# Two expert stages with new starts and ends, and two FFNs whose up projections take tiles that are not yet normed

## The diff under test

FFNs: while the mixer's last tiles are being added up, each residual tile is multiplied by the norm's gain alone and split in high and low (`raw_vector`, `raw_scalar`, `raw_low_vector`); the up projections take these tiles, and VectorE multiplies each result by the root as it takes it from its bank (`normed`). ScalarE now does the first tap, VectorE the other two. The order of VectorE's program is the root's product of tile m, the subtraction for the next chunk, the taps of tile m-1. The second up chunk is rounded in pieces before the FFN starts, and the mixer's squares are closed inside the first up chunk.

Experts: the opening of the sums goes behind the first gather and uses rounded zeros; VectorE copies the gathered rows before it finishes the weights and tables; the next stage's first chunk is fetched by the expert stage itself, into slot 0, and two of its pieces are rounded ahead of the squares. The loop for experts with more than 64 tokens, which these inputs do not enter, is made shorter. The dilated attention has the same additions as the Mamba-2 stage, and its buffers lie in another order.

```diff
@@ -617,6 +618,8 @@
             for out, name, cols in outs:
                 e.matmul(out, high(i, cols).bitcast(F32R), values[0](i).bitcast(F32R), start=i == 0, stop=False)
                 end = e.matmul(out, low(i, cols).bitcast(F32R), values[0](i).bitcast(F32R), start=False, stop=False)
+            if between and i < n_k - 1:
+                between(i)
         end.then_inc(*pe.up("free", chunk.number))
         for out, name, cols in outs:
             for i in range(n_k):
...
@@ -1228,8 +1231,7 @@
         ar = k.arena()
         self.table = ar.take(EXPERTS, 2, NT)
         self.column = ar.take(2, NT)
-        self.slots, self.zero = ar.take(P), ar.take(P)
-        self.zeros_by = k.mats[:, 0:4, :].rearrange("p m n -> p (m n)")
+        self.slots, (self.zero, self.zero_rounded) = ar.take(P), ar.take_twins(P)
         self.f_high, self.f_low = ar.take_rounded(NT, D), ar.take_rounded(NT, D)
         self.weight = [ar.take(NT, ROUTES) for _ in range(2)]
         self.chosen = ar.take(2, NT * EXPERTS)
@@ -1271,6 +1273,9 @@
             for half in self.downs[x]:
                 half.fetch(e, w)
         self.k.ring.close_halves()
+        while self.k.ring.number % RING:
+            self.k.ring.skip()
+        self.then.first_chunk().fetch(e, w)
         self.more_sync(e, w)
 
     def fetch_router(self, e):
@@ -1340,8 +1345,9 @@
 
     def open_tensor(self, e):
 
+        zero = self.zero_rounded.bitcast(F32R)
         for b in range(KD // 2):
-            e.matmul(self.k.banks.of(self.key, "acc", b)[:, :], self.zero, self.zeros_by, start=True, stop=False)
+            e.matmul(self.k.banks.of(self.key, "acc", b)[:, :], zero, across(zero, BANK // P), start=True, stop=False)
 
     def sum_tensor(self, e, x, last):
 
@@ -1392,12 +1398,6 @@
         for t in range(NT):
             end = e.matmul(out, k.mat("ones"), self.both[:, t, :], start=t == 0, stop=t == NT - 1)
         end.then_inc(*pe.up(key, "ranks"))
-        w.wait_ge(*pool.at(key, "zero"))
-        for b in range(KD // 2):
-            _, emptied = banks.next(dve, key, "acc", b)
-            banks.hold(key, "acc", b)
-            w.wait_ge(*emptied)
-        self.open_tensor(e)
 
         def gather(team, part):
             cap = self.cap
@@ -1450,6 +1450,12 @@
 
         for part in range(KD // 2):
             gather(0, part)
+        w.wait_ge(*pool.at(key, "zero"))
+        for b in range(KD // 2):
+            _, emptied = banks.next(dve, key, "acc", b)
+            banks.hold(key, "acc", b)
+            w.wait_ge(*emptied)
+        self.open_tensor(e)
         for x in range(EXPERTS):
             gate_up(x)
             if x == 0:
@@ -1515,6 +1521,8 @@
             silu(x)
             turned_h(x)
             result(x)
+        for q in (0, 1):
+            self.then.first_chunk().round_piece_scalar(e, w, q)
         if layer:
             w.wait_ge(*dve.at("twice"))
             e.activation(k.twice[:, 0, :], k.twice[:, 0, :], ACT.Sqrt).then_inc(*act.up())
@@ -1525,9 +1533,7 @@
             self.squares.square_scalar(e, w, m, k.X[:, m, 0:T], dve.at(key, "out", m))
         w.wait_ge(*dve.at(key, "flag"))
         self.more_scalar(e)
-        self.then.first_chunk().round_piece_scalar(e, w, 0)
         k.root_scalar(e, w, ("moe", layer), SEQ, eps=NORM_EPS * NORM_EPS if layer else NORM_EPS)
-        self.then.first_chunk().round_piece_scalar(e, w, 1)
         act.mark("end", key)
 
     def vector(self, e, w):
@@ -1675,9 +1681,12 @@
 
         for at in (10, 11):
             self.last_steps.step_vector(e, w, at)
-        for part, between in enumerate((weights, shared, tables, lambda: self.last_steps.close_vector(e, w))):
+        for part in range(KD // 2):
             turned_x(0, part)
-            between()
+        weights()
+        shared()
+        tables()
+        self.last_steps.close_vector(e, w)
         w.wait_ge(*dve.now())
         shares(0)
         reduced(self.most, self.loads, ALU.max)
@@ -1698,13 +1707,14 @@
                 turned_x(x // TEAM + 1, x % TEAM)
             if x % TEAM == TEAM - 1 and x // TEAM + 2 < EXPERTS // TEAM:
                 places_of(x // TEAM + 2)
+        self.then.first_chunk().rest_piece_vector(e, w, 0)
         w.wait_ge(*pe.at(key, "sum", EXPERTS - 1))
         for m in range(KD):
             self.out_vector(e, m).then_inc(*dve.up(key, "out", m))
             if m % 2:
                 dve.mark(key, "acc", m // 2)
         self.more_vector(e)
-        self.then.first_chunk().rest_piece_vector(e, w, 0)
+        self.then.first_chunk().rest_piece_vector(e, w, 1)
         k.root_vector(e, w, ("moe", layer), SEQ)
         dve.mark("end", key)
 
...
@@ -2392,10 +2405,15 @@
             for m in (2 * n - 2, 2 * n - 1):
                 if m >= 0:
                     self.squares.square_scalar(e, w, m, k.X[:, m, 0:T], dve.at("ssm out", m))
+                    self.then.raw_scalar(e, w, m)
         self.then.prepare_scalar(e, w)
         for m in (6, 7):
             self.squares.square_scalar(e, w, m, k.X[:, m, 0:T], dve.at("ssm out", m))
+            self.then.raw_scalar(e, w, m)
+            self.then.w_up[1].round_piece_scalar(e, w, m - 6)
         k.root_scalar(e, w, "ssm out", T)
+        for q in (2, 3):
+            self.then.w_up[1].round_piece_scalar(e, w, q)
         act.mark("end", "ssm")
 
     def gate(self, e, w, engine, n):
@@ -2573,9 +2591,18 @@
                 self.w_out[n + 1].rest_vector(e, w)
             else:
                 self.then.prepare_vector(e, w)
+            for m in (2 * n - 2, 2 * n - 1):
+                if m >= 0:
+                    self.then.raw_low_vector(e, w, m)
             for m in (2 * n, 2 * n + 1):
                 k.plain_vector(e, w, "ssm out", m)
-        k.root_vector(e, w, "ssm out", T)
+                self.then.raw_vector(e, w, m)
+        self.then.raw_low_vector(e, w, 6)
+        self.then.raw_low_vector(e, w, 7)
+        for q in range(4):
+            if q == 2:
+                k.root_vector(e, w, "ssm out", T)
+            self.then.w_up[1].rest_piece_vector(e, w, q)
         dve.mark("end", "ssm")
 
     def gpsimd(self, e, w):
@@ -2640,7 +2667,13 @@
         self.k, self.layer, self.before, self.key, a = k, layer, before, ("ffn", layer), k.a
         ar = k.arena()
         self.pad = FFN_CONV - 1
-        (self.H, self.H_low), self.H_high = ar.take_twins(KFF, SEQ), ar.take_rounded(KFF, SEQ)
+        (self.H, self.H_low), early = ar.take_twins(KFF, SEQ), ar.take_rounded(10, SEQ)
+        assert ar.at <= RAW
+        late = k.A_rounded.rearrange("p k t -> p (k t)")[:, 0:12 * SEQ].rearrange("p (k t) -> p k t", k=12)
+        self.h_high = lambda m: early[:, m, :] if m < 10 else late[:, m - 10, :]
+        ar.at = RAW
+        (self.raw, raw_low), raw_high = ar.take_twins(KD, SEQ), ar.take_rounded(KD, SEQ)
+        self.raw_parts = (lambda i: raw_high[:, i, :]), (lambda i: raw_low[:, i, :])
         self.PB, self.acc = ar.take(4, 2, SEQ + self.pad), ar.take(4, 2, SEQ)
         w_up = a["ffn_w_up_2"][layer].rearrange("(k p) (j n) -> p k j n", p=P, j=2)
         self.w_up = [Chunk(k, ("ffn up", layer, n), ((KD, 256), 0, w_up[:, :, 0, n * 256:(n + 1) * 256]),
@@ -2649,8 +2682,28 @@
         self.down = [(0, KFF % 4)] + [(f, 4) for f in range(KFF % 4, KFF, 4)]
         self.w_down = [Chunk(k, ("ffn down", layer, n), ((n_k, D), 0, w_down[:, first:first + n_k, :]))
                        for n, (first, n_k) in enumerate(self.down)]
-        self.x_parts = k.parts_of_A()
         self.squares = PooledSquares(k, ("ffn out", layer), SEQ, [k.rstd[:, 0:SEQ], k.rstd[:, SEQ:]], ar.take(SEQ))
+
+    def raw_vector(self, e, w, m):
+
+        k = self.k
+        w.wait_ge(*k.dve.now())
+        e.tensor_scalar(self.raw[:, m, :], k.X[:, m, 0:SEQ], k.col("ffn_norm")[:, self.layer, m:m + 1], None, ALU.mult
+                        ).then_inc(*k.dve.up(self.key, "raw value", m))
+
+    def raw_scalar(self, e, w, m):
+        k = self.k
+        w.wait_ge(*k.dve.at(self.key, "raw value", m))
+        e.activation(self.raw_parts[0](m).bitcast(F32R), self.raw[:, m, :], ACT.Copy).then_inc(*k.act.up(self.key, "raw high", m))
+
+    def raw_low_vector(self, e, w, m):
+        k = self.k
+        w.wait_ge(*k.act.at(self.key, "raw high", m))
+        e.tensor_tensor(self.raw_parts[1](m).bitcast(F32R), self.raw[:, m, :], self.raw_parts[0](m), ALU.subtract
+                        ).then_inc(*k.dve.up(self.key, "raw low", m))
+
+    def raw_ready(self, part, i):
+        return self.k.dve.at(self.key, "raw low", i) if part else self.k.act.at(self.key, "raw high", i)
 
     def prepare_scalar(self, e, w):
         self.w_up[0].round_scalar(e, w)
@@ -2665,24 +2718,24 @@
     def tensor(self, e, w):
         k, T, key = self.k, SEQ, self.key
         pe, act, dve, pool, banks = k.pe, k.act, k.dve, k.pool, k.banks
-        k.meet(w, self.before)
         first = self.w_up[0]
         parts, outs = (first.high(), first.low()), []
         for t in range(2):
```

(149 more changed lines are left out.)

4 lines of the change are left out of this document (2 added, 2 removed).

## The program it belongs to

```python
def _rms_norm(x, w, eps=RMS_EPS):
    y = xf * lax.rsqrt(jnp.mean(xf * xf, axis=-1, keepdims=True) + eps)
    return (y * w.astype(jnp.float32)).astype(x.dtype)
...
def _conv_ffn(h, w_up, conv_w, w_down):
    u = _causal_depthwise_conv(h @ w_up.astype(h.dtype), conv_w)
    gate, val = u[..., :FFN_DIM], u[..., FFN_DIM:]
    return (jax.nn.silu(gate) * val) @ w_down.astype(h.dtype)
...
def _hier_moe(h, w_group, b_group, w_expert, b_expert, w_gate, w_up, w_down):
    ...
        return (jax.nn.silu(xb @ w_gate[e]) * (xb @ w_up[e])) @ w_down[e]
...
def second_block(x, ...):
    for layer in range(DEPTH):
        ...
        x = x + _conv_ffn(_rms_norm(x, ffn_norm[layer]), ffn_w_up[layer], ffn_conv_w[layer], ffn_w_down[layer])
    return _rms_norm(x, final_norm)
```

## Baseline

| what | measured |
|---|---|
| time, median of 3 runs | 2243.75 us (2243.53 to 2244.0) |
| the profiled execution's own time, its span | 2242.49 us, 2240.7 us |
| busy share: PE, DVE, ACT, POOL | 94%, 45%, 32%, 11% |
| mean granted TensorE clock | 0.975 of full speed |
| L1674 DVE in the expert stages, waits for ACT L1498 | 659.3 us idle, 62 times |
| L2786 DVE tap step of the FFNs, x176 | 0.54 us mean |
| L2810 POOL lower parts of the FFNs, x44 | 2.13 us mean |
| one tile in the first FFN: ACT L2726 Silu, POOL L2808 product, ACT L2728 rounding, ACT L2749 copy from the bank | 0.40, 0.97, 0.42, 0.58 us |

### One profiled run, no edit

The page is one execution under the profiler, slowest core; times in us unless marked ns, Lnnn a source line. Parts: engine busy times, 40 slices in busy tenths (PEclk is TensorE's granted clock), DMA queues, the critical chain, the costliest instruction groups (busy, mean ns, idle before and its releaser), DMA issues. The chain is left out here.

```text
span 2240.7 us, 31183 instructions
## 1 busy us (share of the span) xinstructions
PE 2109.5 (94%) x13462; PEld 1481.8 (66%) x13462; DVE 1003.7 (45%) x1653; ACT 718.4 (32%) x1079; POOL 244.7 (11%) x220
## 2 busy tenths in 40 slices
PE   5999999999999898999999988997899989998998
PEld 3845744444443696444444437975899989998997
DVE  3434411111111564111111107865479846777983
ACT  3234211111111442111111118855545534444552
POOL 0000000000000000000000000046125400002540
PEclk9999899999999999999999999999999999999999
DMA  9777599999999557999999985432345454434542
GB/s 326 252 273 275 227 410 421 421 421 421 421 421 421 192 204 304 417 421 421 422 420 421 421 352 191 151 113 76 113 151 189 174 196 122 113 113 151 188 171 94
DMA packets 216208, 616.86 MB, mean 275 GB/s; under 512 B 20224, under 2 KB 107392, under 8 KB 166656
## 3 DMA queue, kind: packets, MB, share of 16 engines
q1 hardware_dynamic: 208960, 612.01, 71.0%
q10 hardware_dynamic: 7104, 2.76, 0.5%
HBM read 613.69 MB, written 1.05 MB: 274 GB/s over the span
## 5 line engine op out<-in xcount | busy, mean ns | idle before, releaser
L1328 PE MATMUL bank<-ring,arena 128*64 128x512 f32 x2048 | 454.4, 593 | 12.4 <-DMA ring<-in_moe_w_up 12.3
L584 PE MATMUL bank<-normed_rounded,ring_rounded 128*128 128x256 f32 x3424 | 415.5, 283 | 5.0 <-ACT normed_rounded L680 3.4
L584 PEld LDWEIGHTS bank<-normed_rounded,ring_rounded 128*128 128x128 f32 x3424 | 411.2, 189 | 6.9 <-issue 4.3
L1328 PEld LDWEIGHTS bank<-ring,arena 128*64 128x64 f32 x2048 | 149.4, 137 | 305.8 <-issue 304.9
L1674 DVE TENSOR_TENSOR arena<-arena,bank 64x512 f32<-64x512 f32 x64 | 43.6, 681 | 659.3 <-ACT arena L1498 659.3
L303 DVE TENSOR_TENSOR ring_rounded<-ring,ring_rounded 128x4096 fp32r<-128x4096 f32 (+2 forms) x66 | 286.6, 4345 | 115.2 <-ACT ring_rounded L297 115.0
L584 PE MATMUL bank<-arena_rounded,ring_rounded 128*128 128x256 f32 x2336 | 290.9, 284 | 6.8 <-ACT arena_rounded L1927 2.6
L584 PEld LDWEIGHTS bank<-arena_rounded,ring_rounded 128*128 128x128 f32 x2336 | 283.3, 190 | 9.2 <-ACT arena_rounded L1927 3.4
L297 ACT ACTIVATE ring_rounded<-ring 128x4096 fp32r<-128x4096 f32 (+2 forms) x66 | 227.7, 3450 | 39.4 <-DMA ring<-in_ffn_w_down 32.8
L1337 PE MATMUL bank<-ring,arena 128*64 128x512 f32 x1024 | 233.8, 598 | 3.8 <-ACT arena L1505 3.8
L1498 ACT ACTIVATE arena<-bank 64x512 f32<-64x512 f32 x64 | 38.1, 596 | 451.0 <-PE bank L1328 451.0
(11 more groups left out here) (274 smaller groups left out, 2101.4 us busy)
## 6 DMA issues: line engine op xcount, KB each, us to landing
ring<-in_moe_w_gate SPq DMA_DIRECT2D x128, 1024.0 KB, 16.6
ring<-in_moe_w_up SPq DMA_DIRECT2D x128, 1024.0 KB, 18.7
ring<-in_moe_w_down SPq DMA_DIRECT2D x128, 1024.0 KB, 18.4
ring<-in_w_mod SPq DMA_DIRECT2D x24, 2048.0 KB, 11.8
ring<-in_ffn_w_up SPq DMA_DIRECT2D x44, 1024.0 KB, 6.9
ring<-in_ssm_w_in SPq DMA_DIRECT2D x12, 2048.0 KB, 8.3
ring<-in_ffn_w_down SPq DMA_DIRECT2D x10, 2048.0 KB, 8.0
ring<-in_conv_w_in SPq DMA_DIRECT2D x6, 2048.0 KB, 9.1
```

The lines of the kernel that those rows point to most:

```text
L584: end = e.matmul(out, lhs.bitcast(F32R), rhs.bitcast(F32R), start=start and n == 0 and k == 0, stop=stop and n == 2 and k == n_k - 1)
L1328: ends[i] = e.matmul(bank[rows, :], xt[:, n * KD // 2 + j, :], weights[:, j, :], start=n == 0 and j == 0, stop=n == 1 and j == KD // 2 - 1)
```

## On the chip

Change in run time: +0.89%.

| | before | after |
|---|---|---|
| time, median | 2243.64 us (2240.81 to 2244.0, 4 runs) | 2262.18 us (2259.6 to 2267.59, 4 runs) |
| ratio | | 1.0089, 95% interval 1.0068 to 1.0109 |
| profiled execution: own time, span | 2242.49, 2240.7 us | 2267.59, 2265.6 us |
| first products, first expert stage; Mamba-2 stage | 275.27; 1360.35 us | 271.13; 1357.83 us |
| Mamba-2's first product to first FFN's | 283.74 us | 279.47 us |

The change made the kernel slower by some 18.5 us. The profiled execution of after is the longest of its four, so its differences add up to 24.9 us, not 18.5.

A forecast was written before the change was run, and what follows sets the result against it. TensorE was taken as working nearly without a gap, so only stage joints could be won: 2243.75 - 12 (FFN joints) - 7.6 (expert starts) - 5 (expert ends) + 16 (ring of waits) = 2235 us, range 2219 to 2248.

The forecast's parts named there:

- this ring: Up projections: rounding, subtraction, taps, Silu, product, copy, first taps take 13.0 us per chunk against TensorE's 11.4; 16 us lost together.
- a lead: Up projections: lasts some four chunks before the ring of waits costs time, then about 8 us per FFN are lost.
- Four tap steps: Part of the up projections' ring: about 0.5 us each, within 13.0 us per chunk.
- The steps behind them: Part of the up projections' ring: Silu, product, copy and first taps, some 2.9 us by estimate.
- The named other side: Up projections: ring takes 14 us from the first chunk, 47 us lost, 2266 us in all; chance of slower 0.12.
- The joints: Starts of both FFNs: products on unnormed tiles save about 7 us at the first, 5 at the second, 12 together.
- The expert stages: Starts and ends of both expert stages: 7.6 us less for the starts and 5 for the ends.
- a start: Expert stage's opening sums, moved behind the gather, rounded and partly hidden under copies: about 3.8 us less per stage.
- an end: Expert stage's end: rounding of next weights moved ahead of the squares, 2.6 us net, 5 together.
- The rival cause: Up projections, named with the experiments: GpSimd's 4.68 us product, for which ScalarE waits 4.79, alone holds the pace; no chance given.

The follow-up runs named there:

- four reorderings of the same work: Changed kernel with FFN taps ahead of subtraction: 2240.0 us; Silu, product, h rounding ahead of weights' rounding: 2295.26; both: 2253.46; taps and only Silu moved: 2234.44.

## Review

### Why the prediction was wrong

The prediction said 2235 us, and 2262.18 was measured. The main cause of the slowdown is an order of work in the FFNs' up projections: VectorE subtracts the next weights before it does the last taps, ScalarE needs these taps before it goes on, and its next rounding of weights, which the next subtraction needs, stands behind that. This closed ring takes 13.3 us per chunk of weights where TensorE's products take 11.4. It is shown by moving the taps ahead of the subtraction and nothing else: the kernel then took 2240.0 us, 22 less, and the up projections fell from 143.51 and 144.32 us to 134.54 and 132.60 (before the change 128.85 and 128.51).

- **The mechanism was forecast, its size was not.** The prediction named this ring, put it at 13.0 us per chunk, let a lead cover some four chunks, and priced the rest at about 8 us per FFN, 16 together. This is the term that failed. Up projection and down projection together lost 18.6 us in the first FFN and 19.7 in the second, 38.3 in all: 22 of the 27 us between forecast and measurement.
 - The lead was shorter. The prediction counts nine chunks per FFN in its slower case; with a lead of four, five were left to lose 1.6 us each. Seven lost: TensorE waits for the low part of each chunk from the fourth up chunk behind the first on. They took 13.1 to 13.3 us each where they took 11.39 before, 13.2 more in all. What shortened the lead was not tested.
 - The period was 0.3 longer. Four tap steps took 2.77 us while GpSimd worked; they were put at 0.5 us each, and take 2.05 where GpSimd rests. The steps behind them took less than their 2.9 us, and part of the excess was made up.
 - The end of the ring was not thought of. VectorE empties the last bank behind a subtraction and the taps of the tile before, and TensorE waits 3.33 us at the first down product (0.78 before), 2.6 more. In the first FFN 13.2 and 2.6, less 1.0 by which the first chunk is shorter (13.0 us from its first product to the next chunk's, 14.0 before), come to 14.8, and its up projection is 14.7 longer. Behind that wait the granted clock is lower (0.67 of full speed over 10 us), and a wait of 1.00 us for weights follows; the down projections, for which the prediction had no loss, lost 3.9 us each.
- **The named other side came close, in part by luck.** It put the ring at 14 us "from the first chunk on", lost 47 us and got 2266. What happened is 13.3 over seven chunks, with the losses at the down projection, 38.3 in all, and a smaller gain of the expert stages beside it: two errors that partly cancel. The number of chunks alone would not have made the change a loss: by the prediction's own terms seven chunks of 1.6 us in two FFNs are 22 us, and the sum 2242. It took the longer period, the late bank and the down projections as well.
- **The joints were nearly right.** 12 us were expected from products on unnormed tiles; the stretches that end at the FFNs' first products are shorter by 4.3 and 6.4, 10.7 together.
- **The expert stages gave less.** 12.6 us were expected, 8.0 were measured with that part alone in the kernel before (2235.01 us). The terms were there: in the whole change the opening products of the first stage fell from 6.65 to 1.09 us and the root at its end came 3.5 us sooner. With that part alone the first stage's first product came 4.0 us sooner and the two stages' ends, from the last gate and up product to the next stage's first product, were 2.3 and 1.7 us shorter; 3.8 for a start and some 2.5 for an end were expected. The stretch that ends at the second stage's first product gave 1.8 instead of 3.8, and the two loops over the experts took 0.8 and 0.9 us longer. These are small differences between single executions, and why the second start gave less stays open. The profiled execution of the change gained only 2.5 us up to the Mamba-2 stage's first product, where the expert part alone gained 8.2 with the same code up to there: single executions differ by that much.

The sum by measured terms: 2243.6 - 8.0 - 10.7 + 38.3 = 2263.2, against 2262.18. The last two terms come from one profiled execution, so agreement to 1 us is better than they warrant.

The rival cause was that GpSimd's product, which takes 4.68 us when it meets the subtraction, holds ScalarE up by itself. It is not the main cause: with the taps moved alone ScalarE still waited 4.79 us for it in each chunk of the first FFN, and 22 us were gone; before the change ScalarE waited 4.42 us for GpSimd in each chunk, and TensorE did not wait between chunks. With the Silu and the product moved ahead of the rounding instead, the product took 0.74 us, and the kernel took 2295.26.

What holds the period above 11.4 once the taps are moved is open. It was then 12.2 us in the first FFN and 11.8 in the second. With taps and Silu moved and the rounding of h left behind the weights' rounding, the product no longer meets the subtraction, the period is 11.94 in both, and the two up projections take 266.65 us together instead of 267.14: GpSimd's product is not shown to be the next limit. That kernel took 2234.44 us, no better than the expert part alone (2235.01): the up projections, at 133.03 and 133.62 us, still give back most of what the joints win.

### What to carry to other kernels

Where engines run fixed programs and hand work round, follow one item until it comes back to the engine it began at and add the steps up: if the loop is longer than the bounding engine's work per item, the loop is the pace, and the lead only sets from which item on. Then count the items behind the lead, and look at who has to let go of the last buffer. Moving one step of such a loop may open it or close another, so the whole loop is added up again for each order: here four reorderings of the same work took 2240, 2295, 2253 and 2234 us.

### What the runs showed of the hardware

VectorE's subtractions and GpSimd's operations held each other up for whole operations at a time. GpSimd's product of 128x256 took 0.74 us by itself; begun 0.35 us behind the start of a subtraction of 4.42 us it took 4.68 and ended 0.6 us behind it. Begun 0.29 us ahead of the subtraction, in the kernel before, it took 0.97, and the subtraction 4.97 instead of 4.42. The Trainium skill, page "SBUF — State Buffer", section "Who interferes with whom", says that a VectorE instruction with two SBUF inputs contends with a GpSimd instruction that reads SBUF, for a port pair that is locked exclusively. The trace agrees: whichever came second waited for the other's end (0.74 and 4.68, 4.42 and 4.97 us).

A short gap was followed by a lower clock. Behind TensorE's 3.33 us of waiting at the first down product the granted clock of the next 10 us was 0.67 of full speed, a mean between the two levels of 1.2 and 2.4 GHz, and 152 products took 20.85 us where at the pace before (11.39 us for 96) they would take some 18, by estimate; before, behind a wait of 0.78 us at the same place, it was 1.00. With the taps moved alone TensorE waited 1.79 us there in the first FFN and 0.99 in the second, and the clock was 0.83 and 1.00. The seven waits of 1.5 to 1.7 us in the up projection ahead of it, 13.3 us apart, left the clock at 1.00; whether they had a part in the fall behind the longer wait, the runs do not separate. Stretch, busy time of TensorE, its weight load, VectorE, ScalarE and GpSimd, granted clock, DMA share and GB/s, after and before:

```profile
1780.00:1790.00 10.00, 9.19 (x55) 9.22 (x56) 7.22 (x10) 5.42 (x9) 1.46 (x2) 0.67 0.44 181
```

```profile
1773.00:1783.00 10.00, 10.00 (x85) 10.00 (x86) 8.04 (x10) 4.30 (x8) 2.89 (x4) 1.00 0.86 306
```
